# The order of work in the sample's experts, and the place of the sample's attention, in a two-layer streaming encoder

### What does this kernel compute?

```python
h = rmsnorm(x, norm1_g)
z = h @ w_in                                    # xa, ga, xq, q, k, v, three gates
xc, conv_state = causal_conv(xa, ...)           # width 4
ha, lru_state = rg_lru(xc, ...)                 # a scan over time
ya = ha * gelu(ga)
yb, pool_state = pool_mixer(xq, ...)            # windows of 2, 4, 8, 16
o = diff_attn_block(q, k, v, ...)               # two softmaxes, p = p0 - lam * p1, block-causal
yc = rmsnorm(o, subln_g) * (1 - lam_init)
m = g0 * (ya @ proj_a) + g1 * (yb @ proj_b) + g2 * (yc @ proj_c)
x = x + m @ w_out
x = x + peer(rmsnorm(x, norm2_g), ...)          # 8 heads x 16 experts a token, each a row of u and v
```

### What was edited?

In the sample's experts of layer 0 ScalarE does the step's Gelu and diagonals ahead of the projection's copy and the Exp (`next_head_rest`). VectorE does all four dots ahead of `next_maxima` in an even step, `next_normed` between the second and the third dot of the odd step behind it, and `next_out` at that step's end. TensorE does `next_probs` in the odd step, between the halves of its projection. `ROTARY_AT` goes two gathers later.

In layer 1's front: the four sample projections have buffers for their results each (two in SPARE), 0 and 1 run ahead of the pooling products and 2 and 3 behind them, and the weights of 1 and 3 lie in W's slots 2 to 4, free once the fourth projection unit has been read. Keys and values have two buffers (the second in MIX_RINGS), loaded one pair ahead. The first merge blocks of the gates are asked for among the sample's weights, and gates 0 and 1 stand in the first two rounds of the attention, gate 2 ahead of its last values. Layer 0's front and layer 1's experts stay as they were.

```diff
-ROTARY_AT = [min((p for p in range(PICKS) if PREV[p] >= GROUP * (BEGIN_T[2] + FIRST_BLOCK + 2 * u + 2 - u % 2)),
+ROTARY_AT = [min((p for p in range(PICKS) if PREV[p] >= GROUP * (BEGIN_T[2] + FIRST_BLOCK + 2 * u + 2 - u % 2) + 2),
                  default=PICKS) for u in range(SUBS)]
...
-        SW = cut(2, KC * 3 * HW, at=0)
-        SWQ = [SW[:, i, :].rearrange("p (c n) -> p c n", c=KC) for i in range(2)]
-        SQK = cut(2, P)
+        SWQ = W[:, 2:5].rearrange("p s c n -> p (s c n)").rearrange("p (k c n) -> p k c n", k=2, c=KC)
+        SWQ = [SWQ[:, i] for i in range(2)]
+        SCKV = cut(2, 2, 2, HW, at=0)
+        SQK = cut(2, P, at=3 * ROW_UV)
...
                     if g == 1:
-                        sp.wait_ge(*so_sb.at(l, 1))
-                        sp.wait_ge(*pl_ev.at(l, RC))
+                        for i in range(2, SLOTS):
+                            sp.wait_ge(*w_used[i].at(l, FF_USES[i]))
...
                 def past_keys(g):
-                    if g:
-                        sp.wait_ge(*ns_ps.at(l - 1, SUBS + g))
+                    if g == 1:
+                        sp.wait_ge(*so_sb.at(l, 1))
+                        sp.wait_ge(*pl_ev.at(l, RC))
+                    if g >= 2:
+                        sp.wait_ge(*ns_ps.at(l - 1, SUBS + g - 1))
...
                 def past_values(g):
-                    if g:
-                        sp.wait_ge(*no_ps.at(l - 1, SUBS + g))
+                    if g >= 2:
+                        sp.wait_ge(*no_ps.at(l - 1, SUBS + g - 1))
...
                     sample_weights(0)
                     past_keys(0)
                     past_values(0)
                     sample_weights(1)
-                    for g in range(1, PAIRS):
-                        if g + 1 < PAIRS:
-                            sample_weights(g + 1)
+                    sample_weights(2)
+                    for b in range(2):
+                        merge_block(b, FF_USES[b], merge_w[l, b, 0:2])
+                    sample_weights(3)
+                    past_keys(1)
+                    past_values(1)
+                    sp.wait_ge(*nz_ps.at(l - 1, BLOCKS + PAIRS))
+                    for b in range(2, 5):
+                        merge_block(b, FF_USES[b], merge_w[l, b, 0:2])
+                    for g in range(2, PAIRS):
                         past_keys(g)
                         past_values(g)
...
                 if next_begins(k) is not None:
                     next_scores(l, next_begins(k))
+                if next_ends(k) is not None:
+                    next_probs(l, next_ends(k))
                 if next_block(k) is not None:
                     next_qkv(l, next_block(k), range(KC // 2, KC))
...
                     sample_qkv(l, 0)
+                    sample_qkv(l, 1)
...
                     i.then_inc(pl_ps.sem, 1)
+                if l:
+                    sample_qkv(l, 2)
+                    sample_qkv(l, 3)
                 pe.wait_ge(*so_ready.at(l, 1))
...
+                    pe.wait_ge(*nz_ev.at(l - 1, BLOCKS + PAIRS))
                     for g in range(PAIRS):
                         sample_turns(l, g)
-                        if g + 1 < PAIRS:
-                            sample_qkv(l, g + 1)
+                        if g < 2:
+                            gate(l, 0, g)
                         if g:
                             sample_probs(l, g - 1)
                         sample_scores(l, g)
                         if g:
                             sample_values(l, g - 1)
-                    pe.wait_ge(*nz_ev.at(l - 1, BLOCKS + PAIRS))
-                    gate(l, 0, 0)
-                    gate(l, 0, 1)
                     sample_probs(l, PAIRS - 1)
                     gate(l, 0, 2)
...
                     experts(l, s)
-                    if l + 1 < DEPTH and next_begins(k) is not None:
-                        next_probs(l, next_begins(k))
...
+            def next_head_rest(l, k):
                 if next_block(k) is not None:
                     next_z(l, next_block(k))
                 if next_begins(k) is not None:
                     next_exps(l, next_begins(k))
...
                 ff(5)
+                if l:
+                    sample_z(l, 0)
                 act.wait_ge(*oma.at(l, 1))
                 act.activation(RG[:, :, :], RG[:, :, :], ACT.Sqrt).then_inc(root.sem, 1)
...
                     weights(l, s)
+                    if l + 1 < DEPTH:
+                        next_head_rest(l, k)
...
-                    if begins is None:
+                    if ends is None:
                         dots(l, t, s)
                     else:
                         dots(l, t, s, range(2))
+                        next_normed(l, ends)
+                        dots(l, t, s, range(2, GROUP))
+                    if begins is not None:
                         next_maxima(l, begins)
-                        dots(l, t, s, range(2, GROUP))
-                        next_normed(l, begins)
-                    if ends is not None:
-                        next_out(l, ends)
...
                     if s > 0:
                         weigh(l, t, g, s)
+                    if ends is not None:
+                        next_out(l, ends)
```

More of the change, by code:

```diff
@@ L195, in cut @@
                 v = t[:, a:a + n]
-                names = "abc"[:len(shape)]
+                names = "abcd"[:len(shape)]
                 if len(shape) > 1:
@@ L233, in build @@
         NPR = cut(2, 2, 2 * P)
+        SPAREZ = cut(2, 3 * HW, at=ROW_UV // 2)
         cut = parts("MIX_RINGS", 8 * ROW_UV)
@@ L283, in build @@
         SZ = cut(2, 3 * HW, at=10672)
-        SZ = [SZ[:, i:i + 1, :] for i in range(2)]
+        SZ = [SZ[:, i:i + 1, :] for i in range(2)]\
+            + [SPAREZ[:, i:i + 1, :] for i in range(2)]
         rows = cut(D_RNN, at=10672)
@@ L325, in build @@
         CV = [CKV[:, i, 1] for i in range(2)]
+        CKS = [CK, [SCKV[:, i, 0].rearrange("p t e -> p (t e)") for i in range(2)]]
+        CVS = [CV, [SCKV[:, i, 1] for i in range(2)]]
         PARTB = GC[:, D_MODEL:ROW_UV]
@@ L619, in past_keys, with merge_block @@
                 def past_keys(g):
-                    if g:
-                        sp.wait_ge(*ns_ps.at(l - 1, SUBS + g))
+                    if g == 1:
[3 more added lines that the diff above has]
+                        sp.wait_ge(*ns_ps.at(l - 1, SUBS + g - 1))
                     for k in range(2):
-                        sp.dma_start(CK[k], past_k[l, 2 * g + k]).then_inc(cache_in[0].sem, 16)
+                        sp.dma_start(CKS[g % 2][k], past_k[l, 2 * g + k]).then_inc(cache_in[g % 2].sem, 16)
                 def past_values(g):
-                    if g:
-                        sp.wait_ge(*no_ps.at(l - 1, SUBS + g))
+                    if g >= 2:
+                        sp.wait_ge(*no_ps.at(l - 1, SUBS + g - 1))
                     for k in range(2):
-                        sp.dma_start(CV[k], cache_v[l, 0, :, 2 * g + k].rearrange("(t p) e -> p t e", p=P))\
-                            .then_inc(cache_in[1].sem, 16)
+                        sp.dma_start(CVS[g % 2][k], cache_v[l, 0, :, 2 * g + k].rearrange("(t p) e -> p t e", p=P))\
+                            .then_inc(cache_in[g % 2].sem, 16)
+                def merge_block(slot, n, src):
+                    sp.wait_ge(*w_used[slot].at(l, n))
+                    sp.dma_start(two(W[:, slot].rearrange("p c n -> p (c n)")), src.rearrange("k p m -> p k m"))\
+                        .then_inc(w_in_slot[slot].sem, 16)
                 if l:
@@ L671, in half @@
                     return sp.dma_start(WH[i].rearrange("p c n -> p (c n)"), src)
-                for u in range(GB):
+                for u in range(1 if l else 0, GB):
                     for b in range(5):
@@ L848, in sample_rotary @@
                 pool.wait_ge(*nz_ev.at(l - 1, BLOCKS + g + 1))
-                rotate_part(l - 1, SUBS + g, SZ[g % 2], 2)
+                rotate_part(l - 1, SUBS + g, SZ[g], 2)
                 for i in range(2):
@@ L1035, in sample_turns @@
                 for k in range(2):
-                    m = pe.transpose(bank(2, k * P, (k + 1) * P), SZ[g % 2][:, 0, k * HW:(k + 1) * HW], ident[:, :])
+                    m = pe.transpose(bank(2, k * P, (k + 1) * P), SZ[g][:, 0, k * HW:(k + 1) * HW], ident[:, :])
                 m.then_inc(nt2_ps.sem, 1)
@@ L1041, in sample_scores @@
                 pe.wait_ge(*nqk_ev.at(l - 1, SUBS + g + 1))
-                pe.wait_ge(*cache_in[0].at(l, 2 * g + 2))
+                pe.wait_ge(*cache_in[g % 2].at(l, 4 * (g // 2) + 4))
                 d = [slice(m * HD, (m + 1) * HD) for m in range(2)]
@@ L1786, in _ @@
                 else:
-                    sample_z(l, 0)
+                    sample_z(l, 1)
                 for c in range(RC):
@@ L1793, in _ @@
                         .then_inc(pl_ev.sem, 1)
+                if l:
+                    sample_z(l, 2)
+                    sample_z(l, 3)
```

18 lines of the change are left out of this document (6 added, 12 removed).

### What does the profiler show before the change?

How to read it: one execution, slowest core, us unless ns; L and a number is a source line. 1 busy time by engine, 2 the same in 40 slices (tenths; PEclk the granted TensorE clock), 3 DMA queues, 4 the chain that set the end, 5 groups by cost and what they waited for, 6 DMA issues and landing times.

```text
span 2580.0 us, 41455 instructions
## 1 busy us (share of the span) xinstructions
PE 1720.1 (67%) x15964; PEld 1009.1 (39%) x15964; DVE 1542.5 (60%) x4178; ACT 670.2 (26%) x1679; POOL 800.1 (31%) x832
## 2 busy tenths in 40 slices
PE   7999988776677334456778659977676764334443
PEld 6556876653334000022336338856443431000000
DVE  3544166566668888864443520466667678888864
ACT  2423133322222212232222311323312232222211
POOL 0121023333444444333310110132333334444442
PEclk9999999987777555577779778989887776556555
DMA  6134769999999999998744256499999999999996
GB/s 212 64 135 171 293 241 418 417 407 418 420 419 414 421 421 420 396 369 345 313 161 148 106 214 243 188 418 416 405 418 420 419 419 419 420 420 410 361 421 281
DMA packets 158676, 865.49 MB, mean 335 GB/s; under 512 B 20160, under 2 KB 40128, under 8 KB 73488
## 3 DMA queue, kind: packets, MB, share of 16 engines
q0 software_dynamic: 95280, 677.24, 63.9%
q1 hardware_dynamic: 63200, 185.60, 19.2%
HBM read 856.07 MB, written 6.71 MB: 334 GB/s over the span
## 4 chain that ended last, share of the span: by engine, by line
DMA 31%; PE 24%; DVE 14%; issue 9%; PEld 8%; PEldq 4%; ACT 4%; POOL 2%; DVEq 2%; SPq 0%; ACTq 0%; POOLq 0%
DMA MIX_RINGS<-in_peer_uv_dram,IDX 21%; DMA W<-in_peer_uv_dram,IDX 7%; PEld ps L1148 4%; PE ps L964 4%; PEldq L1323 3%; PE ps L943 3%; PE ps L1370 3%; DVE MIX_RINGS L2186 3%; PE ps L1098 3%; PE ps L1321 2%; DVE W L2186 2%; DVEq L1961 2%; POOL MIX_RINGS L885 1%; ACT DG L1720 1%; PE ps L1108 1%
## 5 line engine op out<-in xcount | busy, mean ns | idle before, releaser
L885 POOL DMA_INDIRECT MIX_RINGS<-in_peer_uv_dram,IDX x384 | 429.4, 1118 | 847.0 <-PEq L1323 488.3
L1321 PE MATMUL ps<-MIX_RINGS,DG 32*32 32x512 f32 x6144 | 431.2, 867 | 368.2 <-ACT DG L1720 346.4
L1321 PE MATMUL ps<-W,DG 32*32 32x512 f32 x3392 | 313.3, 959 | 249.2 <-ACT DG L1720 238.4
L885 POOL DMA_INDIRECT W<-in_peer_uv_dram,IDX x212 | 234.2, 1105 | 382.4 <-PEq L1323 325.1
L2186 DVE CUSTOM_DVE_ANT_0 MIX_RINGS<-MIX_RINGS,WQKV_E 128x1024 f32<-128x1024 f32 x176 | 213.4, 1226 | 163.6 <-DMA MIX_RINGS<-in_peer_uv_dram,IDX 157.7
L1321 PEld LDWEIGHTS ps<-MIX_RINGS,DG 32*32 32x32 f32 x6144 | 68.0, 121 | 586.0 <-ACT DG L1720 428.7
L2186 DVE CUSTOM_DVE_ANT_0 MIX_RINGS<-MIX_RINGS 128x1024 f32<-128x1024 f32 x208 | 250.3, 1223 | 72.6 <-DMA MIX_RINGS<-in_peer_uv_dram,IDX 65.3
L1720 ACT ACTIVATE DG<-eyes,WV 128x32 f32<-128x32 f32 x640 | 153.2, 310 | 515.8 <-DVEq L2200 515.8
L2186 DVE CUSTOM_DVE_ANT_0 W<-W,MIX_RINGS 128x1024 f32<-128x1024 f32 x156 | 189.2, 1223 | 50.0 <-DMA W<-in_peer_uv_dram,IDX 45.0
L1714 ACT ACTIVATE GV<-AV 128x4 f32<-128x4 f32 x160 | 32.8, 205 | 694.9 <-DVEq L2188 690.6
L1148 PE MATMUL ps<-HT,W 128*128 128x192 f32 x768 | 153.1, 363 | 70.4 <-issue 47.9
(11 more groups left out here) (369 smaller groups left out, 2743.8 us busy)
## 6 DMA issues: line engine op xcount, KB each, us to landing
W<-in_merge_w_dram SPq DMA_DIRECT2D x40, 1024.0 KB, 4.9
WQKV_E<-in_qkv_w_dram SPq DMA_DIRECT2D x20, 1536.0 KB, 9.9
W<-in_merge_w_dram SPq DMA_DIRECT2D x60, 512.0 KB, 12.8
W<-in_query_w_dram SPq DMA_DIRECT2D x16, 1024.0 KB, 12.5
W<-in_w_in_dram SPq DMA_DIRECT2D x12, 1024.0 KB, 11.2
W<-in_query_w_dram SPq DMA_DIRECT2D x20, 512.0 KB
W<-in_out_w_dram SPq DMA_DIRECT2D x8, 1024.0 KB, 14.4
MIX_RINGS<-in_out_w_dram SPq DMA_DIRECT2D x6, 1024.0 KB, 9.4
```

Of the source, the lines that this page charges most:

```text
L885: pool.indirect_dma_start(UV[r], None, table, bass.IndirectOffsetOnAxis(IDX[:, n % ROUTED, j:j + 1], 0))\
L1321: pe.matmul(ps[o:o + QUAD, n:n + 512], w[a:a + QUAD, :], v[a:a + QUAD, d * 512:(d + 1) * 512], start=p == BEGIN_T[t] * GROUP, stop=False, ...
```

### How long did it take before?

| | us |
|---|---|
| median of three runs | 2585.49 (2578.99 to 2587.11) |
| the profiled execution | 2581.93 |
| its span, first to last instruction | 2580.0 |

### What was predicted before the run?

DMA bounds the prompt's experts; the sample's experts wait for ScalarE's diagonals, layer 1's sample attention for weights by latency and order. 2581.9 - 40 (experts) - 26 (attention) = 2516 us, range 2505 to 2531 (chance 0.57).

### Did it help?

Faster: a run takes 3.0% less time than it did.

The changed kernel takes **2505.96 us** (median of four runs, 2505.14 to 2508.14), beside 2586.3 us for the kernel before on the same chip: a ratio of 0.9696, 95% interval 0.9677 to 0.9716, 80 us less. The forecast was 2516 in a range of 2505 to 2531, so the time lies 1 us inside its lower end.

The account below looks back on a forecast made before the run.

Parts of the forecast that it names:

- The first term: Sample's experts of layer 0: reordered engines let DMA fill to 93%; 40 us less, between 14 and 51.
- the tail: Sample's experts of layer 0, k=13 to 15 behind the last gathers: 31.2 us falls to 23, a gain of 8.
- A full 100% is not to be had: Sample's experts of layer 0: slots come free in twos behind an expert product, so DMA fills to 93%, gaining 32 us.
- The engines' own pair: Sample's experts of layer 0: an even and an odd step cost 26.1 us, or some 22 at full clock, before 34.1.
- Slots, not products, pace the rows: Rival, sample's experts: landing stays near 15 us, DMA fills to 85%, gains 17 and 3; 2538 us, chance 0.16.
- All closes up: Rival, both stretches: full DMA and good sharing, 50 us in the experts and 32 in the attention; 2500 us, chance 0.12.
- What is won is lost again: Rival, sample's experts: odd steps lose what even steps win, Gelu waiting for turned probabilities; rows gain 5; 2560 us, chance 0.08.
- The slower rival: Sample's experts: rows starve in even steps, 18.5 us a step if landing takes over 21 us; 2595 us, chance 0.05.
- One of my signs: Sample's experts: the expert products' wait for ScalarE's diagonals (DG) falls from 6 us to under 1.5.
- Pieces costed at nothing: Sample's experts: POOL's rotary two gathers later costs nothing while the projection's copy it waits for is covered by TensorE's experts.
- The second term: Sample's attention of layer 1: projections ahead of the state's store, attention among the gates; 26 us less, bounds 16 and 33.
- The table load: Rival, odd steps of the sample's experts: each table switch also drains, 1.4 us in five steps, 7 us; 2523, chance 0.02.

Follow-up runs that it names:

- SP's order alone: The changed kernel with layer 1's projection 3 weights asked for ahead of the first two merge blocks in SP's queue; 2499.06 us, ratio 0.9667.
- the last run: The changed kernel with projection 3's weights earlier, first attention round before projection 3, gates later, keys and values 2 ahead of merge blocks; 2485.64 us, ratio 0.962.

### Why was the prediction right, and where its size was off?

**Direction and mechanisms held.** Both parts do what the diff says, and each brings its term; all of it lies in the two stretches named.

**The first term was mis-sized: 40 forecast, 53.3 measured.** From k=1 to 13 it is 1267.19 - 1123.35 = 143.8 us in place of 188.4: 44.6 less, where I took 32 (93%) and set the limit at 43; the tail gave 31.2 - 22.5 = 8.7, forecast 8. Two steps failed. One is the fill of DMA, "A full 100% is not to be had": over those steps DMA moved 399 GB/s in the mean, at a share of 0.97 (421 at 1.01 in their middle), where 93% of 413 is 384. For the 60.40 MB of the forecast that makes 151 us, 37 less, so 5 of the 12.6 us missing. The other is the bytes: I took the 60.40 MB that the kernel before moves up to k=13 as what the changed one has to move there, and it moved 57.49. Up to k=15 both move the same, 65.5 and 65.4 MB. So 3 MB, some 7 us, went behind k=13, and the tail had room for them: DMA moves 352 GB/s there, before 172. Without that the gain could not have passed the limit of 43 at a mean rate below 413.

My reason against 100%, slots that come free in twos behind a product, is true of the trace and has little effect with ten of them: with 13 to 16 us between issue and landing I read that rows are always queued, and even nine slots kept the share at 1.01. The engines' own pair was mis-sized as well, 26.1 us or some 22 at the full clock: with the weights' bytes cut it takes 19.9.

**The rivals.** "Slots, not products, pace the rows" had its premise come true (landing near 15 us) and not its consequence: DMA filled. 9.3 us was no latency that could be carried over; it was read at a share of 0.79. "All closes up" had its first half right, 50 there, and not its second, 32 in the attention. "What is won is lost again" named a chain that is there: in the odd step k=9 ScalarE stands 4.08 us for the turned probabilities ahead of the Gelu. Yet from product to product the odd steps k=7 to 15 take 9.0 to 12.3 us, before 13.8 to 15.6. The slower rival, rows starving, needed landings above 21 us. The chain shows 17.0 us ahead of k=8 and 19.3 ahead of k=12, and these steps take 15.3 and 15.9 us, so it was not far as a mechanism; but from k=6 to 14 a pair takes 21.1 to 27.6, on average 23.8 us, near the 24.1 that its bytes cost in the prediction.

**One of my signs was wrong.** I wrote that the products' wait for DG would fall below 1.5 us. It is still 34.1 us in seven waits, because a wait is put down to the last link: diagonals wait for Gelu, Gelu for dots, dots for rows. The sign to look for was DMA's share, and the wait one and two links further up.

**Pieces costed at nothing** were nothing: POOL's rotary and, beyond what I had said, the place of the maxima; both undone, the time stays. What carries the gain is then, by what is left, ScalarE's order, with the normalising and the turned probabilities that have to move with it; these hang together and were not tried apart.

**The second term was right: 26 forecast, 26.4 in the profile, 24 alone.** Weights 3 let projection 3 start 29.95 us behind projection 0 (forecast 29.5); the projections end after 37.4 us (37 to 38); from the first transposes to the output's first 43.1 us (45); no gate waits. Inside the 43.1 errors offset each other in part: the three rounds took 20.4 us in place of 22.2, the third gate 5.92 in place of 4.8. What I gave as the bound, weights 3 ahead of the merge blocks, was worth 33 with shorter rounds; run, it made 108.6 - 73.1 = 35.5.

**The table load.** In the odd step k=9 above, the load starts 0.01 us behind the copy of the turned probabilities and the Gelu 0.02 us behind its end, so a switch costs 1.28 us. The Trainium skill, "ScalarE: Activation LUTs", section "What ACT_TABLE_LOAD costs", gives 1283 ns and a drain of 1380 ns with it; the trace agrees with the first and shows nothing of the second, so the 7 us of that rival are not there.

### What carries over to other kernels?

When a chain of engines holds the buffers of a stream of transfers, order first what frees a buffer; then price the result by bytes over the rate that the same transfers reach where they are known to be the bound, here 412 GB/s in the neighbouring stage and 421 in the middle of this one, and let a fill below 100% need a reason in rows. Count the bytes between two points at which both kernels have the same transfers behind them; a count that ends earlier holds what one of them had fetched ahead. A landing time read while DMA idles can't be used for a full one. And once a transfer is the bound, the order of the rest can become free: two pieces undone cost nothing here, while the next microseconds lay in the other stretch, in a queue's order and in what TensorE does just before the work on the path.

### What did the runs show of the hardware?

Landing grew with the traffic, from 9.3 to 13.5 us for the rings. With nine slots it was 14.3 us for the rings and 12.3 for W, with ten 13.3 and 16.4 over the same stretch (1121 to 1290), while the rate in its middle (1174 to 1260) stayed at 416 to 421 GB/s. Weighted by the number of gathers that is an estimate of 13.4 and 14.8 us, a tenth less with a slot in ten less: I read landing there as mostly queue.

I had not expected what the gate's place does to the products behind it. In the changed kernel TensorE stands 5.02 us ahead of the output's transposes, and the first merge products run at a granted clock of 0.53 (last row of the stage table of after), near 1.2 GHz. With the gate's 4.87 us of products in that gap the same products run at the full 2.4 GHz:

```profile
1466.60:1470.20 3.60, 3.60 (x17) 3.19 (x18) 0.00 (x0) 0.00 (x0) 0.00 (x0) 1.00 0.00 0
```

So the gate left the path, and on top the 16 products behind it took 3.72 us where they take 6.13 with SP's order alone; they take 3.72 in the last run too, where the gate stands in the same place. That the work ahead is the cause is read from these kernels; a filler of other work was not tried.
